# Modulation part sums made in the first projection and kept in DRAM, column sums moved to the pause ahead of the second projection and among the index scores

## What was changed

The products by silu(c) and the sums over row tiles are made during the first projection, with four `ADA` buffers; `RED` becomes a ring of twelve, and every four are stored in a DRAM tensor. The first 16 (which hold the shift and scale of the mixer) are loaded back after the first attention and their column sums stand in the pause ahead of the second projection, each four in place of four filler products. The other 32 are loaded into the convolution's input buffers and their column sums stand among the first 32 of 48 index scores, one behind each. The modulation is finished in two parts. The loops in the first feed-forward stage are gone.

```diff
-    ADA = [at(f"ADA{b}", [P, KT_N, P], A_R + 65536 + 8192 + 4096 * b) for b in range(2)]
-    RED = [at(f"RED{b}", [P, P], A_R + 65536 + 16384 + 512 * b) for b in range(2)]
+    ADA = [at(f"ADA{b}", [P, KT_N, P], A_R + 65536 + 4096 * b) for b in range(4)]
+    RED = at("RED", [P, 12, P], A_XT + 15872)
+    FIRST_RED = at("FIRST_RED", [P, 16, P], A_R + 73728)
+    red_spill = nc.dram_tensor("red_spill", [12, P, 4 * P], F32, kind="Internal").ap()
...
+    N_ADA, ADA_FIRST = 48, 16
+    ADA_OF_SLAB = {2: 1, **{m: 4 for m in range(3, 10)}, 12: 4, **{m: 3 for m in range(13, 18)}}
...
 # GpSimd, before the first attention
         load_bias(0)
+        def sums_spill(group):
+            pool.wait_ge(ada_red, 4 * group + 4)
+            pool.dma_start(red_spill[group, :, :], RED[:, 4 * (group % 3):4 * (group % 3) + 4, :].rearrange("p a n -> p (a n)")
+                           ).then_inc(red_spilled, 16)
+        pool.wait_ge(silc_ready, 1)
+        for a in range(3):
+            ada_load(a)
+        for a in range(N_ADA):
+            pool.wait_ge(ada_loaded[a % 4], 16 * (a // 4 + 1))
+            pool.tensor_tensor(ADA[a % 4][:, :, :], ADA[a % 4][:, :, :],
+                               silc[:, :].unsqueeze(2).broadcast_to([P, KT_N, P]), ALU.mult).then_inc(ada_prod, 1)
+            if a + 3 < N_ADA:
+                if a:
+                    pool.wait_ge(ada_red, a)
+                ada_load(a + 3)
+            if a % 4 == 0 and a:
+                sums_spill(a // 4 - 1)
+        sums_spill(N_ADA // 4 - 1)
+        pool.wait_ge(red_spilled, 4 * N_ADA)
         load_bias(1)
...
 # GpSimd, after the first attention and ahead of the index scores
+        for group in range(4):
+            pool.dma_start(FIRST_RED[:, 4 * group:4 * group + 4, :].rearrange("p a n -> p (a n)"), red_spill[group, :, :]).then_inc(red_first, 16)
...
+        for group in range(4, N_ADA // 4):
+            j, q = group // 2 - 2, group % 2 * 2
+            back = (CUQ[:, j, q:q + 2, LEAD_N:] if j < PE_TILES else
+                    CU[:, j, PAD + q * 2 * P:PAD + (q + 2) * 2 * P].rearrange("p (a n) -> p a n", a=2))
+            pool.dma_start(back, red_spill[group, :, :].rearrange("p (a n) -> p a n", a=2)).then_inc(red_back, 16)
...
 # TensorE, first feed-forward
-                    if which == 0 and (up or m % 2):
-                        a = m if up else 8 + (m - 8) // 2
-                        ada_sum(grp, a)
...
 # TensorE, the pause
+        def ada_sum(a, red):
+            pe.matmul(TP[1][:, 1, a:a + 1], red, ones[:, 0:1], start=True, stop=True).then_inc(mod_col, 1)
+        pe.wait_ge(red_first, 64)
         for n in range(3):
             pe.wait_ge(odd_ready, n + 1)
             columns(SQ[1], TP[1], n == 0, False).then_inc(odd_used, 1)
-            fill(12, IN2)
+            for a in range(4 * n, 4 * n + 4):
+                ada_sum(a, FIRST_RED[:, a, :])
+            fill(8, IN2)
         pe.wait_ge(even_used, 4)
         columns(SSQ, TP[1], False, False)
         pe.wait_ge(odd_ready, 4)
         columns(SQ[1], TP[1], False, True).then_inc(odd_used, 1)
-        fill(10, IN2)
+        for a in range(12, ADA_FIRST):
+            ada_sum(a, FIRST_RED[:, a, :])
+        fill(6, IN2)
         norm_spread()
         fill(14, IN2)
...
 # TensorE, the index scores
+        pe.wait_ge(red_back, 16 * (N_ADA - ADA_FIRST) // 4)
         pe.wait_ge(roped, 5)
...
                 last.then_inc(idx_scores, 1)
+                if ADA_FIRST + n < N_ADA:
+                    ada_sum(ADA_FIRST + n, red_back_tile(ADA_FIRST + n))
                 n += 1
...
 # VectorE, the first projection, slab m
             if 2 <= m < 10:
                 turned_tile(m - 2)
+            for _ in range(ADA_OF_SLAB.get(m, 0)):
+                ada_reduce(ada_next)
+                ada_next += 1
             if m == 10:
                 sgu_norm()
...
 # VectorE, first feed-forward
-                    if which == 0 and (m < 8 or m % 2):
-                        a = m if m < 8 else 8 + (m - 8) // 2
-                        dve.wait_ge(ada_prod, grp * 12 + (a + 1))
-                        dve.wait_ge(mod_col, grp * 12 + (a + 1))
-                        dve.tensor_reduce(RED[a % 2][:, :], ADA[a % 2][:, :, :].rearrange("p k n -> p n k"), AX.X,
-                                          ALU.add).then_inc(ada_red, 1)
...
-        norm(D, RMS_EPS, first=KT_N, summed=(odd_used, 4))
+        norm(D, RMS_EPS, first=KT_N, summed=(odd_used, 4), ahead=lambda: modulation(slice(0, ADA_FIRST), "g_mix", 0))
...
+        modulation(slice(ADA_FIRST, N_ADA), "g_mlp", 8)      # behind the index scores
```

More of the change, by code:

```diff
@@ L426, in build @@
     usq_ready, u_hi, u_split = sem("usq_ready"), sem("u_hi"), sem("u_split")
-    ada_loaded = [sem(f"ada_loaded{b}") for b in range(2)]
+    ada_loaded = [sem(f"ada_loaded{b}") for b in range(4)]
+    red_spilled, red_first, red_back = sem("red_spilled"), sem("red_first"), sem("red_back")
     ada_prod, ada_red, mod_col, mod_ready = sem("ada_prod"), sem("ada_red"), sem("mod_col"), sem("mod_ready")
@@ L565, in slabs_of, with red_back_tile @@
             body(m, g, g % 2, g // 2)
+    N_ADA, ADA_FIRST = 48, 16
+    ADA_OF_SLAB = {2: 1, **{m: 4 for m in range(3, 10)}, 12: 4, **{m: 3 for m in range(13, 18)}}
+    assert sum(ADA_OF_SLAB.values()) == N_ADA
+    def red_back_tile(a):
+        j, q, at_q = (a - ADA_FIRST) // 8, a % 8 // 2, a % 2 * P
+        if j < PE_TILES:
+            return CUQ[:, j, q, LEAD_N + at_q:LEAD_N + at_q + P]
+        return CU[:, j, PAD + a % 8 * P:PAD + (a % 8 + 1) * P]
     N_HF_BEFORE_OUT = 8 * 3 + 4
@@ L744, in _, with ada_load @@
         load_bias(0)
+        def ada_load(a):
+            pool.dma_start(ADA[a % 4][:, :, :].rearrange("p k n -> p (k n)"), ada[a, :, :]).then_inc(ada_loaded[a % 4], 16)
+        def sums_spill(group):
[17 more added lines that the diff above has]
+        pool.wait_ge(red_spilled, 4 * N_ADA)
         load_bias(1)
@@ L1815, in ffn @@
         def ffn(g0, which, xbase):
[L1816 to L1821, removed]
             def group(grp, m0=0):
@@ L1836, in ffn @@
                 norm_spread()
[L1837 to L1841, removed]
+                group(0, 3)
             else:
@@ L1933, in _ @@
                 pe.wait_ge(psum_free[(g - 1) % 2], (g - 1) // 2 + 2)
+                pe.wait_ge(mod_ready, 2)
                 for t in range(NT):
@@ L2112, in _ @@
         dve.memset(RB[0:33, :], 1.0).then_inc(cleared, 1)
-        for n, s in enumerate((slab_done, psum_free[0], psum_free[1], usq_ready, mod_col, mod_col)):
+        for n, s in enumerate((slab_done, psum_free[0], psum_free[1], usq_ready)):
             dve.memset(keep[:, n:n + 1], 0).then_inc(s, 1)
@@ L2255, in turned_values, with ada_reduce, modulation @@
                 dve.tensor_copy(VV[:, which * NT:(which + 1) * NT, j * P:(j + 1) * P], TPf[1 - which].rearrange("p (t c) -> p t c", t=NT)).then_inc(turn_out, 1)
+        def ada_reduce(a):
+            dve.wait_ge(ada_prod, a + 1)
+            if a >= 12:
+                dve.wait_ge(red_spilled, 16 * (a // 4 - 2))
+            dve.tensor_reduce(RED[:, a % 12, :], ADA[a % 4][:, :, :].rearrange("p k n -> p n k"), AX.X, ALU.add).then_inc(ada_red, 1)
+        def modulation(cols, norm_gain, at_scl):
+            dve.wait_ge(mod_col, cols.stop)
+            seq(dve.tensor_tensor(mod[:, cols], TP[1][:, 1, cols], vec[:, VCOL["b_ada"] + cols.start:VCOL["b_ada"] + cols.stop], ALU.add))
+            dve.scalar_tensor_tensor(out=scl[:, at_scl:at_scl + 8], in0=mod[:, 3 * at_scl + 8:3 * at_scl + 16], scalar=1.0,
+                                     in1=vec[:, VCOL[norm_gain]:VCOL[norm_gain] + 8], op0=ALU.add, op1=ALU.mult).then_inc(mod_ready, 1)
+        ada_next = 0
         for m in range(20):
@@ L2272, in _ @@
             if m >= 18:
+                dve.wait_ge(ada_red, N_ADA)
                 turned_values(m - 18)
@@ L2449, in _ @@
         ffn(FFN1, 0, lambda k: 1.0)
[L2450 to L2455, removed]
         norm(D, RMS_EPS, KT_N, SQF, SSQF, first=7, between=lambda: lo(IN2 + 1, (IN2 + 1) % 2), last_on_pe=True)
```

## The program it belongs to

```python
# first block
h = rms_norm(x, g_pre_mix); z = h @ w_in           # first projection: q, k, v, zu, zv
mix = concat([dilated_attention(q, k, v), spatial_gating(gelu(zu), gelu(zv))]) @ w_out
x = x + rms_norm(mix, g_post_mix)
f = square(relu(rms_norm(x, g_pre_ffn) @ w_ff1)) @ w_ff2      # first feed-forward
x = x + rms_norm(f, g_post_ffn)
# second block
mod = silu(c) @ w_ada + b_ada                      # 1024 x 6144 matrix, one row of input
sh1, sc1, gt1, sh2, sc2, gt2 = split(mod, 6)
h = rms_norm(x, g_mix) * (1 + sc1) + sh1
q, k, v, qi, ki, wi, cu = split(h @ w_in_2)        # second projection
score = sum_h wi[h] * relu(qi[h] @ ki.T / 8)       # index scores, 8 heads of 64
mixed = concat([attention over the 256 best keys by score, conv(cu)])
x = x + gt1 * (mixed @ w_out_2)
h = rms_norm(x, g_mlp) * (1 + sc2) + sh2
x = x + gt2 * (square(relu(h @ w_up)) @ w_down)
return rms_norm(x, g_final)
```

## The kernel as it stood

| what | value |
|---|---|
| median of 3 runs | 2674.46 us (2669.04 to 2674.89) |
| profiled execution: its time, its span | 2672.25 us, 2670.3 us |
| TensorE matmul (PE) | 2553.0 us, 96% |
| VectorE (DVE) | 1538.6 us, 58% |
| ScalarE (ACT) | 983.9 us, 37% |
| GpSimd (POOL) | 425.8 us, 16% |
| chain that ended last, by engine | PE 81%, DVE 9%, ACT 4%, issue 4% |

### One profiled run, no edit

One profiled execution on the slowest core, in us unless ns is written; L12 is line 12 of the kernel. 1 busy time (PEld: TensorE's weight loads), 2 busy tenths in 40 slices (PEclk: granted clock), 3 DMA queues, 4 the chain that ended last, 5 costly groups with the idle time before them and its releaser, 6 DMA issues.

```text
span 2670.3 us, 29912 instructions
## 1 busy us (share of the span) xinstructions
PE 2553.0 (96%) x11284; PEld 2052.0 (77%) x11284; DVE 1538.6 (58%) x2107; ACT 983.9 (37%) x1464; POOL 425.8 (16%) x395
## 2 busy tenths in 40 slices
PE   7999899989999999999999998898999999999996
PEld 5888788877888888888774786665878888888875
DVE  5242785375344343346647988775356666666665
ACT  4111576133022021122215676435244443334441
POOL 0000664002121121111000320111001111111111
PEclk9999999999999999999899999999999999999998
DMA  4111122133222222221310111000211111111111
GB/s 169 41 47 35 40 80 70 55 141 104 71 94 80 80 95 71 87 95 64 142 36 8 44 52 37 5 8 20 103 40 56 40 53 51 64 56 45 47 48 71
DMA packets 54643, 169.77 MB, mean 64 GB/s; under 512 B 7559, under 2 KB 11399, under 8 KB 54471
## 3 DMA queue, kind: packets, MB, share of 16 engines
q1 hardware_dynamic: 36784, 104.01, 11.8%
q0 software_dynamic: 17728, 63.98, 6.9%
HBM read 151.79 MB, written 12.68 MB: 62 GB/s over the span
## 4 chain that ended last, share of the span: by engine, by line
PE 81%; DVE 9%; ACT 4%; issue 4%; DMA 0%; SPq 0%; DVEq 0%; POOL 0%; ACTq 0%; POOLq 0%
PE G L1547 38%; PE G L2052 13%; PE TP L2075 10%; PE G L1567 4%; PE TP L1982 2%; ACT TK L1321 2%; PE G L1900 1%; PE G L1916 1%; PE TP L1770 1%; PE G L1749 1%; PE TP L1590 1%; PE TP L1613 1%; PE TP L1720 1%; PE TP L1775 1%; ACT T L1307 1%
## 5 line engine op out<-in xcount | busy, mean ns | idle before, releaser
L1547 PE MATMUL G<-XH,whi 128*128 128x512 f32 x1232 | 388.9, 397 | 2.5 <-ACT T L1307 1.1
L1547 PE MATMUL G<-XL,whi 128*128 128x512 f32 x1232 | 380.4, 390 | 0.0
L1547 PE MATMUL G<-XH,wlo 128*128 128x512 f32 x1232 | 380.0, 390 | 0.0
L992 ACT ACTIVATE whi<-raw 128x1024 fp32r<-128x1024 f32 x119 | 125.3, 1053 | 417.5 <-PE G L1547 378.4
L1547 PEld LDWEIGHTS G<-XH,whi 128*128 128x128 f32 x1232 | 228.6, 188 | 53.2 <-issue 6.7
L1547 PEld LDWEIGHTS G<-XH,wlo 128*128 128x128 f32 x1232 | 231.5, 188 | 48.9
L1547 PEld LDWEIGHTS G<-XL,whi 128*128 128x128 f32 x1232 | 231.5, 188 | 48.8
L2124 DVE TENSOR_TENSOR wlo<-raw,whi 128x1024 fp32r<-128x1024 f32 x107 | 130.9, 1225 | 114.5 <-ACT whi L992 114.2
L2775 DVE SCALAR_TENSOR_TENSOR XT<-TP,mod,XT 128x512 f32<-128x512 f32 x214 | 160.4, 750 | 49.1 <-PE TP L2075 48.8
L2075 PE MATMUL TP<-UOH,RH 128*128 128x512 f32 x428 | 166.9, 390 | 2.6 <-issue 1.5
L2763 DVE TENSOR_TENSOR RL<-raw,RH 128x256 fp32r<-128x256 f32 x214 | 96.2, 452 | 126.5 <-ACT RH L1472 126.5
(11 more groups left out here) (352 smaller groups left out, 4723.9 us busy)
## 6 DMA issues: line engine op xcount, KB each, us to landing
raw<-slabs SPq DMA_DIRECT2D x183, 512.0 KB, 3.5
ADA<-ada POOLq DMA_DIRECT2D x48, 512.0 KB, 3.8
x_spill<-XT POOLq DMA_DIRECT2D x2, 4096.0 KB, 14.4
BIAS<-tab_spill POOLq DMA_DIRECT2D x8, 960.0 KB, 4.7
XT<-xT SPq DMA_DIRECT2D x8, 512.0 KB, 9.5
XRE<-xT POOLq DMA_DIRECT2D x8, 512.0 KB, 3.8
XRE<-x_spill POOLq DMA_DIRECT2D x8, 512.0 KB, 3.6
XT<-x_spill POOLq DMA_DIRECT2D x1, 4096.0 KB, 14.5
```

The costliest lines, as they stand in the source:

```text
L992: act.activation(whi[b][:, :, :].rearrange("p k n -> p (k n)"), raw[b][:, :], ACT.Copy).then_inc(hi_ready, 1)
L1547: last = pe.matmul(G[b][:, half, :], w[b][:, k, :], x[:, k, half * HALF:(half + 1) * HALF], start=(at_k == 0 and n == 0), stop=(at_k == KT ...
```

## Measured

Change in run time: +2.1%.

The changed kernel takes 2730.07 us (median of 4 runs, 2727.37 to 2732.62) against 2673.69 us of the kernel before, a ratio of 1.0213 with a 95% interval of 1.0198 to 1.0229: 56 us slower. The profiled execution has a span of 2730.8 us, 60.5 us more than that of the kernel before.

The account below looks back on a forecast made before the run. The matrix engine, busy for 96% of the span, was taken to bound the kernel: 2674.5 - 12.5 (feed-forward) + 8 (sums among scores) + 0.5 = 2670.5 us, with 8 chances in 10 for 2662 to 2679 us.

Parts of the forecast that it names:

- The products of the first projection should hardly wait: First projection: the 48 multiplies and reductions moved there make the products wait little; 0 to 2 us allowed.
- The feed-forward gives back 12 to 13 us: First feed-forward: without the 48 column sums, their wait and the reductions, the stage gains 12 to 13 us.
- The pause costs nothing: Pause ahead of the second projection: 16 sums replace 16 filler products of similar length, at about no cost.
- The strongest way to the other side: Index scores: each sum costs 0.5 us (16 us), reductions delay one product 3 us: about 2681 us; slower by >0.2%: 0.18.

## Afterwards

### Why the prediction was wrong

The forecast was 2670.5 us, a small gain; measured were 2730.1 us, 56 us slower than the kernel before.

**The main cause: the granted clock of TensorE among the index scores fell to half, which the prediction did not consider.** It saw that the scores of even and odd heads overlap on the two halves of the array and that a 128-row sum between them ends this, and priced it at 0.25 us a score, 8 us in all. Measured were 57.1 us: the 48 scores took 111.9 us instead of 54.8. With the overlap gone, half of the array is idle while a score runs, and the granted clock stood at 0.50 for 92 us, though the profile shows TensorE busy nearly without a pause. Adding nothing but 32 one-column sums of 128 rows to the kernel before made it 2728.4 us. The same number of one-column products of 64 rows, written by turns into two banks of the output memory instead of one (a difference that no run tests alone), left it at 2671.8 us and the clock at 1.00. And 64 full-array products more behind the sums made the changed kernel 20 us faster (2710.3 us), with the clock at 1.00.

How much of the 57.1 us belongs to which can be estimated. At full clock a score of 384 columns with its sum took 1.15 us, against 0.745 before. At half clock the periods were 2.08, 2.51, 2.94 and 3.37 us for 384 to 768 columns; their halves, with the 0.11 us added by which half of 2.08 falls short of 1.15, stand against 0.745 to 1.227 us before. That makes 16 us for the lost overlap and the sums, and so 41 us for the clock; the kernel with the added full-array products gives the same 16 us. The loss that was foreseen was priced at half of its size; the one that was missed is two and a half times as large. The Trainium skill describes in "TensorE: Matmul & The Clock Gate" (Part 1, "What's actually happening") a gate that sets the clock by how busy the engine has been; the runs here agree only if busy means more than the profile's busy time, since that was 100% at half clock.

**"The products of the first projection should hardly wait", 0 to 2 us: wrong, 16.8 us.** The step counted the vector engine's own time, 10.4 us of a slab's 11.8, with each instruction at the length that it had alone. Beside GpSimd's multiplies the split of the weights, which reads two SBUF tensors, took up to 4.6 us instead of 1.23; the reduction, which reads one, was no longer than alone. That lengthened the vector engine's slab to 14.8 us, and products waited for the split. Without the multiplies, but with all reductions, loads and stores, the projection took 242.4 us, as before the change. The prediction had the warning in its own sum: with 1.4 us of slack in a slab, a split that grows by 3.4 us is more than enough. With three and four reductions by turns the same 48 pieces cost nothing there (242.4 us).

**"The feed-forward gives back 12 to 13 us": right in kind, too small.** It gave 17.6 us. Leaving out the sums alone gave 10.1 us (8.6 us of sums and 2.4 us of wait were forecast for that part: 11.0). By difference, taking the reductions, multiplies and loads out of the stage was worth 7.5 us, where the prediction, beyond those 2.4 us of wait, had allowed 0.6 to 2.1 us.

**"The pause costs nothing": nearly right.** With sixteen sums in place of sixteen fillers it changed by 0.9 us in the profiled pair. Over the profiled executions of all kernels with these sums it took 51.0 to 54.2 us, over those without them 45.4 to 50.2 us, so some 1 to 4 us may belong to the sums there; no run tests them alone. The second projection took 74.2 us in the one trace of the kernel before, and 75.7 to 75.9 us in three runs whose code there was the same, so its 1.6 us need not come from the change.

**"The strongest way to the other side", 2681 us, had the right place and not the right size.** It let each sum drain both halves of the array and cost 0.5 us; each cost 1.8 us, clock included.

The sum as measured: -17.6 (feed-forward) + 16.8 (first projection) + 57.1 (scores) + 0.9 + 1.6 (pause and second projection) and about 2 us behind the scores, where the second feed-forward had 4.2 us more and the stages ahead of it 1.8 us less. That comes to about the 60.5 us between the two profiled spans; the medians lie 56 us apart, since the time of unchanged stages varies from execution to execution. With the overlap kept, by sums in halves of 64 rows, the changed kernel took 2673.5 us; with the reductions spread as well 2664.5 us, 0.33% under the kernel before.

### What to carry to other kernels

Before anything is put between matmuls of less than full height, look whether neighbours overlap: compare the period of a pair with twice the length of a full-array matmul of the same columns. A full-height instruction between them costs the overlap and perhaps the clock; one of the same height may cost nothing (32 of them cost the scores 0 us against 56 us). A place in which TensorE seems to have time is worth something only if what is put there keeps the array working: 32 sums in waits ahead of the scores made the scores 20 us longer, for the clock fell there and the scores did not bring it back for 56 us.

When an engine's work is moved beside another engine's, add up the collisions and not only the busy times: here a split of 1.2 us that met two of GpSimd's multiplies took 4.6 us, and 10.4 us of work no longer fitted into 11.8.

### What the runs showed of the hardware

- Overlapped 64-row fp32 matmuls kept the clock at 1.00 when they started with it (54.8 us for 48 scores). When they started without it, they ran at half clock for 56 us before it came back, and took 74.9 us.
- TensorE's busy share said nothing of the clock: it was 100% from 1412 to 1460 us at clock 0.50 in the kernel before with 32 sums of 128 rows among its scores, and 97% at clock 1.00 in the changed kernel with 64 full-array matmuls added, whose scores took 23 us less.
- One-column fp32 sums cost 0.21 us each between full products (10.1 us for 48, a wait of 2.4 us included), 0.23 us in a row of sixteen at full clock (3.63 us), 0.31 us in a row of 32 behind the scores, within which the clock fell to half (mean 0.71), and 1.8 us each between overlapping 64-row scores, most of it by the clock.
- Four rows of eight such sums, each behind a full product, left the clock at 1.00.
- The split of two SBUF tensors took 1.22 us alone, up to 3.3 us beside one multiply of GpSimd and up to 4.6 us beside two; the reduction of one SBUF tensor took 2.0 us with or without them.
